# Second-tail weights in their own places, earlier exponentials, and rounded value rows from 92 on, in a hybrid encoder layer

## The chip, the cores and the metric

One core of a Trainium2 chip runs the whole layer as one program. The time is device microseconds of an execution. TensorE, VectorE, ScalarE, GpSimd and SyncE run their own instruction lists and meet at semaphores; SyncE and GpSimd here issue the DMA transfers.

## The reference, cut to what matters

```python
h = layer_norm(x)                                        # 512 tokens of 1024
z = h @ w_in + b_in                                      # Fourier | dilated q,k,v | memory q | gates
y_a, y_b, y_c = fourier(z) @ w_a, dilated(z) @ w_b, memory(z) @ w_c
merged = g0 * y_a + g1 * y_b + g2 * y_c                  # g = sigmoid(gates)
h = layer_norm(ALPHA * h + merged @ w_o)
# PEER: 8 heads, the 16 best of 128 x 128 experts per token and head
q = (h @ w_pq).reshape(n_tok, 8, 2, 64)
s1, s2 = q[:, :, 0] @ sub_keys1.T, q[:, :, 1] @ sub_keys2.T
experts, sc = top16(top16(s1) + top16(s2))               # 128 experts a token
act = softmax(sc) * gelu(sum(u_tab[experts] * h))        # 16384 rows of 1024, float32
h = layer_norm(ALPHA * h + sum(act * v_tab[experts]))
```

## The kernel before, in words

The tokens are four tiles of 128. The mixing sublayer ends in two *tails*: the first for tile 0, the second for tiles 1 to 3. A tail is a list of units made by `tail_units` and `gate_units`: gate products (`G`), branch products (`Yo`), output products (`WO`), then, after the tile's normalisation on VectorE (`first_norm`), transposes (`h1T`), queries (`Q`) and key scores (`SC`). TensorE does the units in the list's order; between the first tail's `WO` and its transposes stand the first `EARLY_NEXT` units of the second tail, two gate products. Weights come in chunks of 256 columns, mostly 1,024 KB (512 and 256 KB for two of the branches), through a ring of places: four, and three from the second tail's first chunk on, which is number `late` (45) in the list of `chunk_plan`. SyncE's `load` issues them in that order, each after the last unit that read its place.

PEER is done in two ways. For tiles 0 and 1 rows are *gathered*: GpSimd issues an indirect DMA for each of 256 pairs of a row of `u_tab` and one of `v_tab` (rings of five places), VectorE takes the dot with the token (L1630) and, `LAG` = 25 pairs later, adds the weighted value row (L1656). Constants say how many pairs VectorE does in which stage: `YO_PAIRS` and `TAIL_PAIRS` in the second tail, then `NORM_PAIRS`, `TOP_PAIRS` and `REST_PAIRS` beside the table dots, `X_PAIRS` in the scatter stage, `V_PAIRS` in the two halves of the value sums. The value rows of the pairs in the scatter stage are summed by TensorE and not VectorE, in two full-precision matmuls each (`SUMMED`).

For tiles 2 and 3 the whole table is read, *densely*: 128 rows of 128 experts. TensorE takes the dots of a table row with 256 tokens (`table_dots`, unit `S`, columns from `in_u_cols`, three places), ScalarE applies gelu. VectorE meanwhile finds the dense tiles' best keys and hands their logits to ScalarE, which takes their exponentials ahead of unit S56 (`EXP_AT`); VectorE makes shares of them after five further pairs (`SHARE_AFTER`), TensorE transposes keys and shares after S60 (`ET`). The scatter stage (`X`, 32 steps) spreads the shares over the 128 x 128 grid by one-hot matmuls whose operands VectorE makes.

Last come the value sums (`table_sums`): a table row is one matmul for each of two token tiles and two halves of 512 columns, all accumulated in PSUM. Rows 0 to 59 alternate with the dots of rows 68 to 127. From row 66 on the value table has six places, and SyncE loads a row when the row six before it is summed. Rows in `FAST` (every second one from 71 to 123) are done in three passes of rounded operands: ScalarE writes the rounded table row and activations (`high_parts`, L1205 and L1207, three rows ahead), VectorE what rounding lost (`low_parts`, L1704 and L1706, two rows ahead, in place of the table row), and TensorE adds high x low, high x high and low x high: twelve matmuls in place of four in full precision. The rounded rows have two places. VectorE's list has for each row the low parts first and then its share of pairs:

```python
            for i in range(CW):
                if CW + i + LOW_AHEAD in FAST:
                    low_parts(CW + i + LOW_AHEAD)
                pairs(v_pairs(1, i), v_pairs(1, i + 1))
```

Rows 125 to 127 (`last_sums`) end the accumulation; VectorE ends the gathered tiles' sums with a normalisation and then normalises the two dense tiles.

Of the kernel before, what the change touches and what calls it, by code (L numbers as in the profile page):

```python
# [25 lines left out]
DK = D // P  # L26
MEM = 256
CHUNK = 256
RING = 4
LATE_RING = 3  # L30
# [16 lines left out]
KEYS = 128  # L47
# [23 lines left out]
ACT_LAG = 2  # L71
YO_PAIRS, TAIL_PAIRS = 52, 62
TOP_PAIRS = 42
NORM_PAIRS = 6
REST_PAIRS = 8
SHARE_AFTER = 5
# [3 lines left out]
KEY_BITS, ROW_BITS = 7, 11  # L80
X_PAIRS = (14, 0)
V_PAIRS = (92, PAIRS_IN - TAIL_PAIRS - NORM_PAIRS - TOP_PAIRS - REST_PAIRS - sum(X_PAIRS) - 92)
# [6 lines left out]
LAST = 3  # L89
WIDE_FROM = 66  # L90
FAST = range(71, KEYS - LAST, 2)
HIGH_AHEAD, LOW_AHEAD = 3, 2
# [6 lines left out]
DOTS_UNTIL = 7  # L99
HELD, EXP_AT = 48, 56  # L100
TOP_FROM, TOP_END = 0, 56
# [13 lines left out]
EARLY_GATES = 2  # L115
EARLY_NEXT = 2

# [184 lines left out]
def chunk_plan():  # L302

    c = []
    for n in range(4):
        c.append((("kv", n), ("kT", 2 * n + 1) if n < 2 else ("vm", n - 2, 1)))
    for n in list(ZA) + list(QK):
        c.append((("in", n), ("z", 2 * n + 1)))
    for n in QC:
        c.append((("in", n), ("z", 2 * n + 1)))  # L310
    for n in VV:
        c.append((("in", n), ("v", n - VV[0], TILES - 1)))
    final = {}
    for key, _ in tail_units():
        if chunk_of(key) is not None:
            final[chunk_of(key)] = key
    c += list(final.items())
    late = next(i for i, (key, _) in enumerate(c) if key == ("in", GA[0], 1))
    out, held, loads = [], {}, {}
    for i, (key, last) in enumerate(c):  # L320
        slot = i % RING if i < late else (i - late) % LATE_RING
        loads[slot] = loads.get(slot, 0) + 1
        out.append((key, last, slot, held.get(slot), 16 * loads[slot]))
        held[slot] = last
    return out, late


def build(nc, x, mem, rel_bias, ln0_g, ln0_b, w_in, b_in, w_a, w_b, w_c, w_mem_kv, w_o,
# [11 lines left out]
    with ctx:  # L340
# [3 lines left out]
        def sem(name):  # L344
            return ctx.enter_context(nc.semaphore(name))
# [4 lines left out]
        def parts_at(name, kb, size, k):  # L350

            with nc.sbuf_tensor(f"below_{name}", [P, kb * K], F32), nc.sbuf_tensor(name, [P, size * K], F32R) as t:
# [7 lines left out]
                  for halves in ((66, 70), (130, 134), (84, 152), (60, 156))]  # L360
        v_high = parts_at("v_high", 178, 8, 2)
        v_low = parts_at("v_low", 144, 24, 2 * TAB_RING)
        a_high = parts_at("a_high", 100, 4, 4)
# [4 lines left out]
        def at(kb, size):  # L368
            return arena[:, kb * K:(kb + size) * K]
# [27 lines left out]

        slot23 = at(162, 16).rearrange("p (s k n) -> p s k n", s=2, k=DK)
        o_1 = at(146, 15).rearrange("p (k s) -> p k s", k=10)
        zT = at(106, 32).rearrange("p (t s) -> p t s", t=16)  # L400
# [69 lines left out]
        beta_out, beta_copied, bias_in = sem("beta_out"), sem("beta_copied"), sem("bias_in")  # L470
        ring_in = [sem(f"ring_in{j}") for j in range(RING)]
        full = sem("psum_full")
# [68 lines left out]
        def v_parts(e):  # L541

            j = v_turn(e)[0]
            return v_high[:, FAST.index(e) % 2, :], v_low[:, j + TAB_RING if j < TAB_RING else j - TAB_RING, :]

# [8 lines left out]
        def landed_at(n):  # L554
            return 16 * (n // ROWS + 1)

        def split_chunk(n):
# [11 lines left out]
        def _(sp):  # L569
# [3 lines left out]
            def load(i):  # L573
                key, _, slot, before, _ = chunks[i]
                what, n = key[0:2]
                if before is not None:
                    wait_full(sp, before)
                dst = slot01[:, slot] if slot < 2 else slot23[:, slot - 2]
                w = {"kv": w_mem_kv, "in": w_in, "a": w_a, "b": w_b, "c": w_c, "o": w_o, "pq": w_pq}[what]
                sp.dma_start(dst[:, 0:w.shape[2], :], w[n]).then_inc(ring_in[slot], 16)  # L580
# [13 lines left out]
            for i in range(8, 15):  # L594
# [8 lines left out]
                         ).then_inc(bias_in, 16)  # L603
            for i in range(15, len(chunks)):
                load(i)
# [68 lines left out]
        def _(pool):  # L674
# [48 lines left out]

            for p in range(PAIRS_IN):
                if p < GN * TOPK:
                    if p % TOPK == 0:
                        pool.wait_ge(expert_ready, p // TOPK // STEP_PAIR + 1)
                    u_row(*divmod(p, TOPK))
                if p >= LAG:
                    v_row(*divmod(p - LAG, TOPK))  # L730
# [3 lines left out]
        def _(pe):  # L734
# [4 lines left out]
            def chunk(key):  # L739
                _, _, slot, _, value = chunk_at[key]  # L740
                pe.wait_ge(ring_in[slot], value)
                return slot01[:, slot] if slot < 2 else slot23[:, slot - 2]

# [308 lines left out]
        def _(sca):  # L1052
# [146 lines left out]
            def high_parts(e):  # L1199

                f, (j, turn, _) = FAST.index(e), v_turn(e)
                sca.wait_ge(vt_landed[j], 16 * (turn + 1))
                if f >= 2:
                    sca.wait_ge(vt_used, FAST[f - 2] + 1)
                nc.scalar.activation(v_parts(e)[0], v_place(e), ACT.Copy).then_inc(v_high_ready, 1)  # L1205
                sca.wait_ge(regated, (e - CW) // GRP + 1)
                nc.scalar.activation(a_parts(e)[0], acts[:, act_slot(e), :], ACT.Copy).then_inc(v_high_ready, 1)  # L1207
# [645 lines left out]
```

## Time and profile before

| | |
|---|---|
| time, three runs | 1702.58, 1708.12, 1710.2 us (median 1708.12) |
| profiled execution | 1703.91 us, span 1702.1 us, mean granted clock 0.991 |
| TensorE matmul busy | 1621.9 us (95%) |
| VectorE, ScalarE, GpSimd busy | 1168.9 (69%), 258.3 (15%), 639.2 us (38%) |
| DMA | 510.55 MB, mean 300 GB/s |
| chain that ended last | TensorE 77%, DMA 11%, VectorE 8% |

Times are us from the span's start. PE is TensorE's matmul, PEld its weight load, DVE VectorE, ACT ScalarE, POOL GpSimd, SP SyncE; `L745` is line 745 of the kernel. A full-precision matmul shows as two records, so a plain row of the value sums is eight and a rounded one twelve. PEclk is the granted TensorE clock as a share of 2.4 GHz.

### The profile page before, as it was taken

To read this page: it belongs to the slowest core of one execution; us is meant where nothing else is said; L and a number is where in the kernel's file an instruction comes from. 1 tells how busy PE (TensorE), PEld (TensorE's weight loads), DVE (VectorE), ACT (ScalarE), POOL (GpSimd) and SP (SyncE) were. 2 spreads that over 40 slices of the span, in tenths; PEclk is the share of its full clock that TensorE was granted. 3 is DMA by queue.
4 is the path that set the end of the run, shared out by engine and by line. 5 is a ranking of instruction groups with operands and counts; after the bars stand their busy time and mean duration, and the time that the engine had idled before them with its cause. 6 is when DMAs were issued, how large, how long until landed. Compare 5 with 4: busy or idle time off the path is not lost.

```text
span 1702.1 us, 19051 instructions
## 1 busy us (share of the span) xinstructions
PE 1621.9 (95%) x6984; PEld 1175.4 (69%) x6984; DVE 1168.9 (69%) x2518; ACT 258.3 (15%) x540; POOL 639.2 (38%) x536
## 2 busy tenths in 40 slices
PE   8999999998999989999999889999999999999995
PEld 7788878986555675787888666666666666555563
DVE  4443158225878788999975998776866865288858
ACT  2201024202111102110102221100010010021210
POOL 2000000001574564444551234656645464255531
PEclk9999999999999999999999999999999999999998
DMA  8514300665999987989997678999999999799993
GB/s 299 205 51 132 110 32 1 211 242 191 343 390 383 385 344 290 337 315 379 378 375 248 198 222 277 410 409 409 409 410 410 405 410 404 295 385 409 401 353 141
DMA packets 153673, 510.55 MB, mean 300 GB/s; under 512 B 14520, under 2 KB 41145, under 8 KB 144965
## 3 DMA queue, kind: packets, MB, share of 16 engines
q0 software_dynamic: 74672, 271.55, 41.9%
q1 hardware_dynamic: 78908, 237.79, 37.7%
q8 instruction: 56, 0.92, 0.2%
q14 instruction: 37, 0.30, 0.0%
HBM read 497.71 MB, written 16.29 MB: 302 GB/s over the span
## 4 chain that ended last, share of the span: by engine, by line
PE 77%; DMA 11%; DVE 8%; issue 2%; ACT 1%; POOL 1%; SPq 0%; DVEq 0%; POOLq 0%; ACTq 0%
PE ps L745 76%; DMA arena<-in_u_cols_dram 5%; DMA arena<-in_v_tab_dram,experts 4%; DMA arena<-in_v_tab_dram 1%; DVE arena L1615 1%; PE ps L757 1%; DVE arena L1656 1%; DVE arena L1630 1%; DVE arena L1619 1%; DMA arena<-in_w_in_dram 1%; DVE arena L1696 1%; DVE hotg L1619 1%; DVE arena L1304 0%; POOL arena L707 0%; DVE arena L1307 0%
## 5 line engine op out<-in xcount | busy, mean ns | idle before, releaser
L745 PE MATMUL ps<-arena 128*128 128x256 f32 (+6 forms) x5536 | 1361.6, 406 | 34.8 <-DVE arena L1619 8.9
L745 PEld LDWEIGHTS ps<-arena 128*128 128x128 f32 (+2 forms) x5536 | 954.0, 187 | 416.0 <-issue 213.2
L707 POOL DMA_INDIRECT arena<-in_u_tab_dram,experts x256 | 315.6, 1233 | 665.9 <-DVE dots L1630 380.2
L719 POOL DMA_INDIRECT arena<-in_v_tab_dram,experts x256 | 313.2, 1223 | 189.5 <-DVE arena L1656 120.7
L1630 DVE CUSTOM_DVE_ANT_0 arena<-arena 128x1024 f32<-128x1024 f32 x256 | 312.5, 1223 | 64.1 <-DMA arena<-in_u_tab_dram,experts 64.0
L1656 DVE SCALAR_TENSOR_TENSOR arena<-arena,coef 128x1024 f32<-128x1024 f32 x240 | 309.4, 1289 | 65.7 <-DMA arena<-in_v_tab_dram,experts 63.6
L1057 ACT ACTIVATE arena<-ps 128x256 f32<-128x256 f32 (+2 forms) x204 | 85.0, 420 | 713.0 <-PE ps L745 645.6
L1057 ACT ACTIVATE arena<-ps,bT 128x128 f32<-128x128 f32 (+2 forms) x68 | 36.5, 537 | 297.8 <-PE ps L745 297.8
L745 PE MATMUL ps<-hT_low,w_high 128*128 128x512 f32 x160 | 63.3, 395 | 0.6 <-DVE hT_low L1356 0.6
L745 PE MATMUL ps<-hT_high,w_high 128*128 128x512 f32 x160 | 62.9, 393 | 0.0
L745 PE MATMUL ps<-hT_high,w_low 128*128 128x512 f32 x160 | 62.7, 392 | 0.0
L1704 DVE TENSOR_TENSOR v_low<-arena,v_high 128x1024 fp32r<-128x1024 f32 x27 | 33.0, 1222 | 35.5 <-ACT a_high L1207 35.5
L745 PE MATMUL ps<-v_low,a_high 128*128 128x512 f32 x108 | 50.5, 468 | 6.5 <-DVE a_low L1706 6.4
L1205 ACT ACTIVATE v_high<-arena 128x1024 fp32r<-128x1024 f32 x27 | 28.6, 1058 | 164.4 <-DMA arena<-in_v_tab_dram 129.1
L700 POOL DMA_DIRECT2D arena<-in_ln_g_dram x1 | 0.6, 550 | 126.8 <-PE ps L745 126.8
L1520 DVE MAX8 v<-arena 128x8 f32<-128x128 f32 x128 | 27.6, 275 | 26.8 <-ACT arena L1057 26.8
L1412 DVE CUSTOM_DVE_ANT_0 arena<-ps,arena 128x512 f32<-128x512 f32 (+1 forms) x32 | 16.6, 555 | 39.9 <-PE ps L745 39.8
L757 PE MATMUL ps<-ident,arena 128*128 128x128 f32 x208 | 29.9, 296 | 14.1 <-DVE arena L1307 8.2
L745 PE MATMUL ps<-v_high,a_low 128*128 128x512 f32 x108 | 42.8, 397 | 0.0
L745 PE MATMUL ps<-v_high,a_high 128*128 128x512 f32 x108 | 42.7, 395 | 0.0
L1474 DVE TENSOR_TENSOR arena<-arena,ps 128x128 f32<-128x128 f32 (+1 forms) x32 | 13.3, 416 | 40.4 <-PE ps L745 28.2
L1615 DVE TENSOR_TENSOR arena<-iota_x,keyT 128x2048 f16<-128x2048 f16 x32 | 39.0, 1217 | 0.1
(146 smaller groups left out, 934.8 us busy)
## 6 DMA issues: line engine op xcount, KB each, us to landing
arena<-in_u_cols_dram SPq DMA_DIRECT2D x128, 512.0 KB, 6.8
arena<-in_v_tab_dram SPq DMA_DIRECT2D x128, 512.0 KB, 6.8
arena<-in_w_in_dram SPq DMA_DIRECT2D x37, 1024.0 KB, 5.8
arena<-in_w_o_dram SPq DMA_DIRECT2D x8, 1024.0 KB, 7.7
arena<-in_w_pq_dram SPq DMA_DIRECT2D x8, 1024.0 KB, 7.3
gates_kept<-arena SPq DMA_DIRECT2D x16, 512.0 KB, 3.5
arena<-gates_kept SPq DMA_DIRECT2D x8, 1024.0 KB, 10.3
beta_copies<-beta_rows SPq DMA_DIRECT2D x1, 4608.0 KB
```

The source lines that it names most:

```text
L707: nc.gpsimd.indirect_dma_start(out=u_ring[:, n % ROWS, :], out_offset=None, in_=u_tab[0], in_offset=bass.IndirectOffsetOnAxis(ap=experts[: ...
L719: nc.gpsimd.indirect_dma_start(out=v_ring[:, n % ROWS, :], out_offset=None, in_=v_tab[0], in_offset=bass.IndirectOffsetOnAxis(ap=experts[: ...
L745: return nc.tensor.matmul(dst, lhsT, rhs, start=start, stop=stop, skip_group_check=True)
L757: last = nc.tensor.transpose(bank(key, n * P, (n + 1) * P), src, ident[:])
L1057: nc.scalar.activation(dst, src, func, **kw).then_inc(done, 1)
L1205: nc.scalar.activation(v_parts(e)[0], v_place(e), ACT.Copy).then_inc(v_high_ready, 1)
L1520: c.add(nc.vector.max(v12[:, i, x, top], src))
L1615: c.link(nc.vector.tensor_tensor(hots[:, b % 2].rearrange("p g x e t -> p (g x) e t"), iota_x[:].unsqueeze(1).broadcast_to([P, n, KEYS, BI ...
L1619: last = nc.vector.tensor_tensor(hotg[b % 2][:, g], hots[:, b % 2, g, 0].unsqueeze(1).broadcast_to([P, 2, KEYS, BI]), gateT[:, b * BT // B ...
L1630: nc.vector.tensor_tensor_reduce(row, row, h[:, GATHER[s // HEADS], :], 1.0, 0.0, ALU.mult, ALU.add, dots[:, s % 2, k:k + 1]).then_inc(u_u ...
L1656: nc.vector.scalar_tensor_tensor(out=y_acc, in0=row, scalar=by, in1=y_acc, op0=ALU.mult, op1=ALU.add).then_inc(v_used, 1)
L1704: nc.vector.tensor_tensor(v_l, v_place(e), v_h.bitcast(F32), ALU.subtract).then_inc(v_low_ready, 1)
```

## The change

Five things change. (1) The first two chunks of the second tail get two places of their own (`EXTRA`), in memory that the value rows' ring uses later; SyncE loads them ahead of the first tail's last four chunks (the `WO` weights), and GpSimd waits, before pair 25 and so before its first value row, for the units that read them. `EARLY_NEXT` is 1: one gate unit of the second tail stands before the transposes and not two. (2) The pair counts: 2 more pairs in the second tail, 5 more beside the table dots, 5 fewer in the scatter stage, 2 fewer in the last half of the value sums. (3) The exponentials stand ahead of S51 and not S56. (4) `FAST` has every second row from 71 to 91 and every row from 92 to 124: 44 and not 27. (5) The rounded rows from 92 on have four places.

```diff
-YO_PAIRS, TAIL_PAIRS = 52, 62
+YO_PAIRS, TAIL_PAIRS = 54, 64
-REST_PAIRS = 8
+REST_PAIRS = 13
-X_PAIRS = (14, 0)
+X_PAIRS = (9, 0)
-FAST = range(71, KEYS - LAST, 2)
+DENSE_FROM = 92
+FAST = list(range(71, DENSE_FROM, 2)) + list(range(DENSE_FROM, KEYS - LAST))
+SPARSE = FAST.index(DENSE_FROM)
+HIGH_PLACES = 4
-HELD, EXP_AT = 48, 56
+HELD, EXP_AT = 48, 51
-EARLY_NEXT = 2
+EARLY_NEXT = 1
+EXTRA = 2
...
+    held = {RING + j: ("S0", PAIRS - 1) for j in range(EXTRA)}
     for i, (key, last) in enumerate(c):
-        slot = i % RING if i < late else (i - late) % LATE_RING
+        if i < late:
+            slot = i % RING
+        elif i < late + EXTRA:
+            slot = RING + i - late
+        else:
+            slot = (i - late - 1) % LATE_RING
...
+        v_high_wide = [parts_at(f"v_high_wide{kb}", kb, 8, 2) for kb in (40, 48)]
...
+        slot45 = at(124, 16).rearrange("p (s k n) -> p s k n", s=2, k=DK)
...
-            return v_high[:, FAST.index(e) % 2, :], v_low[:, j + TAB_RING if j < TAB_RING else j - TAB_RING, :]
+            f = FAST.index(e)
+            high = v_high[:, f % 2, :] if f < SPARSE else v_high_wide[(f - SPARSE) % HIGH_PLACES // 2][:, (f - SPARSE) % 2, :]
+            return high, v_low[:, j + TAB_RING if j < TAB_RING else j - TAB_RING, :]
...
-            for i in range(15, len(chunks)):
+            for i in range(15, late - 4):
+                load(i)
+            for i in range(EXTRA):
+                load(late + i)
+            for i in list(range(late - 4, late)) + list(range(late + EXTRA, len(chunks))):
                 load(i)
...
             for p in range(PAIRS_IN):
+                if p == LAG:
+                    for i in range(EXTRA):
+                        wait_full(pool, chunks[late + i][1])
...
-                if f >= 2:
+                if 2 <= f < SPARSE:
                     sca.wait_ge(vt_used, FAST[f - 2] + 1)
+                elif f >= SPARSE:
+                    sca.wait_ge(vt_used, FAST[f - HIGH_PLACES] + 1)
```

## Rows read from the trace of the kernel before

**Rows 1.** Timeline of TensorE, 286 to 420 us (start, us, instruction, xcount [idle before])

```profile
367.97 14.05 PE L745 MATMUL ps<-arena 128*128 128x256 f32 x64 [0.75 <-issue]
...
387.08 12.24 PE L745 MATMUL ps<-arena 128*128 128x384 f32 x32 [5.05 <-DMA arena<-in_w_in_dram]
...
399.16 1.04 PE L757 MATMUL ps<-ident,arena 128*128 128x128 f32 x8
```

**Rows 2.** Timeline of TensorE, 640 to 715 us: one query unit, 128x384

```profile
653.75 5.43 PE L745 MATMUL ps<-arena 128*128 128x384 f32 x16
```

**Rows 3.** Busy by window: us, PE, PEld, DVE, ACT, POOL (x), PEclk, DMA share, GB/s

```profile
361.00:368.00 7.00, 6.25 (x57) 6.08 (x55) 2.23 (x8) 1.10 (x3) 0.00 (x0) 1.00 0.96 308
...
387.00:399.00 12.00, 11.92 (x32) 6.94 (x33) 0.85 (x1) 0.58 (x1) 0.00 (x0) 0.86 0.34 144
```

**Rows 4.** Timeline of SyncE's DMA issues, 295 to 475 us

```profile
356.45 0.33 SPq L580 DMA_DIRECT2D arena<-in_w_c_dram  x1
...
361.00 6.58 SPq L580 DMA_DIRECT2D arena<-in_w_o_dram  x4
...
382.06 0.33 SPq L580 DMA_DIRECT2D arena<-in_w_in_dram  x1
```

**Rows 5.** Timeline of VectorE, 355 to 470 us: end of the first tile's normalisation

```profile
386.57 1.28 DVE L1307 SCALAR_TENSOR_TENSOR arena<-arena,rs 128x1024 f32<-128x1024 f32 x1
```

**Rows 6.** Timeline of VectorE, 840 to 950 us: logits, stall, transposes

```profile
872.09 0.42 DVE L1591 TENSOR_TENSOR gate<-best 128x256 f32<-128x256 f32 x1
...
883.10 1.27 DVE L1656 SCALAR_TENSOR_TENSOR arena<-arena,coef 128x1024 f32<-128x1024 f32 x1
...
899.74 0.42 DVE L1599 TENSOR_REDUCE gate_sum<-gate 128x16 f32<-128x256 f32 x1 [15.36 <-ACT gate L1226]
...
914.99 0.49 DVE L1491 CAST keyT<-ps 128x128 f16<-128x128 f32 x2 [7.02 <-PE ps L757]
```

**Rows 7.** Busy time by window: the scatter stage

```profile
926.00:1044.00 118.00, 100.37 (x625) 77.50 (x623) 108.57 (x151) 24.73 (x52) 34.13 (x26) 1.00 0.68 202
```

**Rows 8.** Timeline of TensorE, 1380 to 1702 us: rows of the value sums

```profile
1531.74 3.59 PE L745 MATMUL ps<-arena 128*128 128x512 f32 x8
...
1537.91 3.59 PE L745 MATMUL ps<-arena 128*128 128x512 f32 x8
...
1556.51 0.50 PE L745 MATMUL ps<-v_low,a_high 128*128 128x512 f32 x1 [2.47 <-DVE a_low L1706]
...
1600.33 0.50 PE L745 MATMUL ps<-v_low,a_high 128*128 128x512 f32 x1 [1.67 <-DVE a_low L1706]
...
1671.02 13.89 PE L745 MATMUL ps<-arena 128*128 128x512 f32 x32
```

**Rows 9.** Busy time by window: the value sums after row 71

```profile
1498.00:1565.00 67.00, 64.53 (x202) 38.78 (x203) 58.87 (x77) 15.11 (x23) 43.70 (x36) 0.97 1.00 394
...
1565.00:1603.00 38.00, 34.10 (x112) 20.30 (x111) 31.91 (x43) 6.82 (x10) 17.37 (x15) 1.00 1.03 410
...
1603.00:1671.00 68.00, 68.00 (x222) 41.61 (x221) 44.52 (x47) 15.54 (x22) 30.80 (x21) 1.00 0.95 347
```

**Rows 10.** Timeline of VectorE, 1655 to 1703 us: the last two weighings

```profile
1673.79 2.67 DVE L1656 SCALAR_TENSOR_TENSOR arena<-arena,coef 128x1024 f32<-128x1024 f32 x2 [1.84 <-DMA arena<-in_v_tab_dram,experts]
```

**Rows 11.** Groups by line and shape (busy us, mean ns | idle before, releaser)

```profile
L1630 DVE CUSTOM_DVE_ANT_0 arena<-arena 128x1024 f32<-128x1024 f32 x256 | 312.5, 1223 | 64.1 <-DMA arena<-in_u_tab_dram,experts 64.0
...
L1656 DVE SCALAR_TENSOR_TENSOR arena<-arena,coef 128x1024 f32<-128x1024 f32 x240 | 309.4, 1289 | 65.7 <-DMA arena<-in_v_tab_dram,experts 63.6
...
L1704 DVE TENSOR_TENSOR v_low<-arena,v_high 128x1024 fp32r<-128x1024 f32 x27 | 33.0, 1222 | 35.5 <-ACT a_high L1207 35.5
...
L1706 DVE TENSOR_TENSOR a_low<-arena,a_high 128x256 fp32r<-128x256 f32 x27 | 11.2, 416 | 0.0
```

**Rows 12.** Timeline of ScalarE, 850 to 950 us: the 50th dots (S50) taken

```profile
878.97 0.38 ACT L1057 ACTIVATE arena<-ps 128x256 f32<-128x256 f32 x1 [3.07 <-PE ps L745]
```

**Rows 13.** Waits from 692 to 926 us (total us, times, longest)

```profile
PEld ps L745 <- DMA arena<-in_u_cols_dram: 13.8, 18, 1.8
```

More of the change, by code:

```diff
@@ L318, in chunk_plan @@
     late = next(i for i, (key, _) in enumerate(c) if key == ("in", GA[0], 1))
-    out, held, loads = [], {}, {}
+    out, loads = [], {}
+    held = {RING + j: ("S0", PAIRS - 1) for j in range(EXTRA)}
     for i, (key, last) in enumerate(c):
-        slot = i % RING if i < late else (i - late) % LATE_RING
+        if i < late:
[4 more added lines that the diff above has]
+            slot = (i - late - 1) % LATE_RING
         loads[slot] = loads.get(slot, 0) + 1
@@ L470, in build @@
         beta_out, beta_copied, bias_in = sem("beta_out"), sem("beta_copied"), sem("bias_in")
-        ring_in = [sem(f"ring_in{j}") for j in range(RING)]
+        ring_in = [sem(f"ring_in{j}") for j in range(RING + EXTRA)]
         full = sem("psum_full")
@@ L555, in landed_at, with ring_place @@
             return 16 * (n // ROWS + 1)
+        def ring_place(slot):
+            return (slot01, slot23, slot45)[slot // 2][:, slot % 2]
         def split_chunk(n):
@@ L577, in load @@
                     wait_full(sp, before)
-                dst = slot01[:, slot] if slot < 2 else slot23[:, slot - 2]
+                dst = ring_place(slot)
                 w = {"kv": w_mem_kv, "in": w_in, "a": w_a, "b": w_b, "c": w_c, "o": w_o, "pq": w_pq}[what]
@@ L741, in chunk @@
                 pe.wait_ge(ring_in[slot], value)
-                return slot01[:, slot] if slot < 2 else slot23[:, slot - 2]
+                return ring_place(slot)
             def mm(dst, lhsT, rhs, start, stop):
```

## The prediction

> **What bounds the kernel now.** I read the timeline of TensorE first, to find where it is not back to back, then the other engines at those places. Three places touch the change.
>
> First, between the two tails. After the first tail's last product (four `WO` units, 14.05 us) TensorE waits 5.05 us for a weight chunk, and the two gate units behind it take 12.24 us, where a unit of this shape takes 5.43 us elsewhere [rows 1, 2]: 1.4 us more than two of those, at a mean granted clock of 0.86 over those 12 us, part of them at 1.2 and not 2.4 GHz [rows 3]: the wait also cost speed after it. The reason is in SyncE's queue: that chunk's load is issued at 382.06, when `WO` ends and frees its slot [rows 4]. VectorE's normalisation, which the transposes at 399.16 need, was over at 387.85 [rows 5].
>
> Second, around the end of the table dots. VectorE has its logits at 872.51, then stands 15.36 us until ScalarE's exponentials, does three pairs, and stands 7.02 us more for the transposes [rows 6]. In the scatter stage it is the other way round: VectorE is busy 108.57 of 118 us, TensorE 100.37 [rows 7]. VectorE sets the pace there.
>
> Third, the value sums after row 71. A plain row (four full-precision matmuls) and a rounded one (twelve passes) alternate with a period of 6.17 us, of which the plain row has about 3.45 (the last four take 13.89) and the rounded 2.72 [rows 8]. But TensorE is not always the bound: from the rounded row at 1556.51 (row 89) to that at 1600.33 (row 101) twelve rows took 43.82 us, 3.65 each instead of 3.09, while DMA moved 410 GB/s [rows 8, 9]. From 1603 to 1671 TensorE is busy all 68 us and DMA has come down to 347 GB/s [rows 9]. At the very end VectorE waits for gathered rows, and its last weighing ends at 1676.46; 25.6 us of work on VectorE, then the store, follow [rows 10].
>
> **The change part by part**, against the profiled execution (span 1702.1 us, 1703.9 us in all; the median of the three timed runs is 1708.1, 4.2 above it).
>
> *Weights in their own places.* The chunk for the second tail's first gates is loaded before the `WO` weights, so the 5.05 us go. Only one gate unit is left ahead of the transposes: 382.06 + 5.4 = 387.5, then the transposes wait for the normalisation until about 388, not 399.2. The second gate unit, 5.3 us, comes later. Net: 399.2 - 388.0 - 5.3 = -5.8 us. What is late next is the normalisation, by 0.4 us, inside this sum. GpSimd's new wait, ahead of its 26th pair, has all its later gathers behind it, and VectorE behind those; it asks for units that TensorE does before VectorE's first weighted unit of this tail, and the 26th pair comes six such units later, so I put it at 0.
>
> Against it: two loads of 1,024 KB now stand in SyncE's queue between the one at 356.45 and the four `WO` loads from 361.00 [rows 4]. In 361 to 368 DMA moved 308 GB/s at a busy share of 0.96 [rows 3]. 2.10 MB at 308 GB/s are 6.8 us, 2.3 more than the 4.55 us between those issues; at the 410 GB/s of later stages 5.1 us, 0.6 more. I take 1.5, ends 0 and 3. The Trainium skill (DMA: Bandwidth & Descriptors, section "Queues, rings and completion order") says that each DMA engine takes one ring's descriptors in ring order. By that rule the `WO` weights can't overtake the two loads and the upper value holds; were they shared out evenly it would be near 0. No row here decides.
>
> The two extra pairs in the second tail are hidden: VectorE starts on its pairs 11 us earlier, TensorE goes on 6 us earlier, so VectorE gains 5 us and two pairs cost 2 x (1.22 + 1.29) = 5.0 us [rows 11]. Without that cover they would cost those 5 us.
>
> *Exponentials at the 51st dots.* ScalarE takes the dots before it at 878.97 [rows 12], so the exponentials come near 880, 7 us after the logits and before VectorE's fifth pair ends at 884.37 [rows 6]. The stall of 15.36 us goes and five more pairs, 5 x 2.5 = 12.5 us, go into it. VectorE still waits for the same transposes at 914.99: nothing gained or lost on VectorE. But the gathers of five pairs (5.2 MB) now run beside the last eight or nine dots. Earlier dots, beside gathers, waited 13.8 us in 18 waits for their table columns [rows 13]; over the 53 dots before 886.7 that is 0.26 us each, so 8 of them +2 us, ends 0 and 4.
>
> *Scatter stage.* Five dots fewer on VectorE: 5 x 1.22 = -6.1 us [rows 11]; TensorE also loses five weighings and stays below VectorE. I take -6, ends -6.5 and -4.5 (VectorE has about 9 us of waits there, some of which may stay).
>
> Front together: -5.8 + 1.5 + 2 - 6 = -8.3.
>
> *Rows 92 to 124 in three passes.* 17 rows go from 3.45 to 2.72 us on TensorE: -12.4 if nothing else bounds. VectorE gets 17 more low parts at 1.22 + 0.42 = 1.64 us, +27.9 us [rows 11]; ScalarE's high parts go with them, and it is far from busy. The stretch splits where the gathers for dots end (about row 100).
> Up to there DMA bounds, so faster rows alone give nothing. The two pairs moved to the second tail are four transfers of 512 KB, 2.1 MB less: 5.1 us at 410 GB/s. VectorE, 58.87 of 67 us and then 31.91 of 38 us busy [rows 9], gets about eight more low parts, 13 us, into 14 us of idle time. That cover is thin; I take -3, ends -5 and +6.
> From row 101 to the end of row 124, before: 1600.33 to 1671.02 + 3.45 = 74.1 us [rows 8]. After: TensorE 24 x 2.72 = 65.3; VectorE 24 x 1.64 + 20 x 1.29 = 65.2; DMA (24 rows and 25 gathers of 0.524 MB) 25.7 MB at 410 GB/s, 62.7. Three bounds within 3 us of each other don't run without waits; I take 68, so -6, ends -8.8 and 0.
> At the end VectorE has low parts up to row 124, where they stopped at 123 and a plain row gave it 3.45 us of lead; five weighings, up to 4 us of gather waits as now [rows 10], and the same closing work follow. I put +3, ends 0 and 5.
> Rear: -3 - 6 + 3 = -6.
>
> The Trainium skill (the same page, section "Specifications") gives about 358 GB/s as the limit of HBM for one core. By it the last part would take 71.8 us and not 68, and the whole change 4 us less. The trace does not agree: 410 GB/s over 38 us [rows 9].
>
> Sum: -8.3 - 6 = -14.3 us: 1702.1 to 1687.8 in the span, 1689.6 in all; against the median 1708.1, **1693.8 us**, told as 1694.
>
> **The rivals.**
> 1. *The rear gives nothing.* Value table, gathers, ScalarE, VectorE and TensorE form one loop over six places, and every row now passes all of it; each gathered row that is late delays a low part behind it. For: the idle of 2.47 and 1.67 us ahead of rounded rows [rows 8] is this. Against: from 1603 on TensorE has none. Rear 0, front -8.3 or -5: 1700 to 1703.
> 2. *VectorE becomes the bound, slower.* Place: rows 92 to 124. It decides as soon as VectorE's time for a row, 1.64 + 0.86 x 1.29 = 2.75 us without a wait, is above TensorE's 2.72, so it is on the edge already, and it holds in full if VectorE's waits (8 + 6 us in rows 71 to 101, 23.5 us after [rows 9]) stay as they are. Then its +27.9 less the two pairs' 5.0 stand at the end: +22.9 - 8.3 = +14.6, 1723 us. Against: most of those waits are for rows that TensorE had not yet freed, and vanish when VectorE is late.
> 3. *All of TensorE's gain shows:* rear -12.4, front -8.3 to -11.5: 1684 to 1687.
> 4. *The moved exponentials don't do what they should:* if the logits come later than the 50th dots' end by more than the present 7 us lead, ScalarE, which also empties the dots' banks, holds up TensorE by the excess. A few us; 1697.
>
> **How the numbers follow.** Forecast 0.57 (its own range 1687 to 1700), rival 1 0.20, rival 2 0.09, rival 3 0.10, rival 4 0.04. Less than 0.5%, 8.5 us, can't be told from no change here. Faster than 1699.6: 0.54 of the forecast's, all of rival 3, a little of rivals 1 and 4: 0.70. Slower than 1716.7: 0.08 of rival 2 and 0.01 of the rest: 0.09. The same: 0.21. Range 1683 to 1710: below it -25, the sum of most favourable ends; above it rival 2's upper half and runs like the highest of the three.
>
> **What would show it.** Right: TensorE without a wait between `WO` and the transposes, these at about 388 + 1.5; no 15 us wait of VectorE on the exponentials; a scatter stage near 112 us; rows 101 to 124 in some 68 us. Wrong: waits for `WO` weights over 3 us, dots much slower than 3.5 us between 880 and 915, or TensorE waiting at most rows from 92 on for low parts, with VectorE near fully busy and its last weighing more than 10 us behind row 124. A lower granted clock after such waits would add to it; the one in the tail cost 1.4 us.

## The result and the profile after

The changed kernel took 1689.32 us (median of four runs, 1687.46 to 1690.04) against 1707.66 us before (four runs, 1702.58 to 1710.2): a ratio of 0.9892 with a 95% interval from 0.9877 to 0.9907. The forecast was 1694 us, faster, with a range from 1683 to 1710. The profiled execution took 1689.09 us (span 1687.3, mean granted clock 0.989). So between the two profiles there are 14.8 us (1702.1 - 1687.3), and between the medians 18.3: the profiled execution of before was 3.8 us quicker than its median, that of after stands at its own. In which stage a slower execution of the kernel before loses the 3.5 us between these two figures no trace shows.

The whole in one table, starts read from TensorE's timelines of the two profiles (us from the span's start; for the scatter stage it is the end of its last matmul; the last column is the stage's length after minus before):

```
stage ends with                                before     after    length, difference
second tail's first WO unit                     586.82    585.18    -1.6
first table dots (S0)                           692.30    690.17    -0.5
transposes of keys and shares                   914.46    914.26    +1.9
scatter stage's last matmul                    1042.73   1036.03    -6.5
row 71 of the value sums                       1497.95   1491.24     0.0
row 101                                        1600.33   1591.56    -2.1
row 125                                        1674.45   1657.02    -8.7
end of the span                                1702.1    1687.3     +2.6
```

Between the tails, TensorE's timeline (start, us, instruction, xcount [idle before]), where [rows 1] showed 5.05 us of waiting and transposes at 399.16:

```profile
359.73 7.31 PE L770 MATMUL ps<-arena 128*128 128x128 f32 x64
370.74 20.93 PE L770 MATMUL ps<-arena 128*128 128x256 f32 x80 [3.71 <-DMA arena<-in_w_o_dram]
392.39 1.09 PE L782 MATMUL ps<-ident,arena 128*128 128x128 f32 x8 [0.72 <-DVE arena L1334]
```

The wait for the gate chunk has gone, the transposes come 6.8 us earlier, and a new wait stands ahead of the `WO` products: TensorE waits 3.71 us for their weights. SyncE's issues (as in [rows 4]) and the windows (as in [rows 3]) show why:

```profile
357.61 0.43 SPq L598 DMA_DIRECT2D arena<-in_w_in_dram  x1
358.09 0.43 SPq L598 DMA_DIRECT2D arena<-in_w_pq_dram  x1
360.81 6.58 SPq L598 DMA_DIRECT2D arena<-in_w_o_dram  x4
```

```profile
361.00:368.00 7.00, 6.04 (x55) 5.84 (x53) 2.23 (x8) 0.98 (x3) 0.00 (x0) 1.00 1.00 414
368.00:387.00 19.00, 16.26 (x67) 13.80 (x68) 2.97 (x7) 0.00 (x0) 0.00 (x0) 0.91 0.77 300
```

DMA is full from 361 to 368 (share 1.00, 414 GB/s, where it moved 308 before), and in the window of the `WO` products the granted clock is 0.91 on the mean: after its wait TensorE ran for a while at 1.2 and not 2.4 GHz. The loads land in the order of their issue: the gate chunk 8.1 us after 357.61, the next 10.1 us after 358.09, and the first `WO` chunk 9.9 us after 360.81, at 370.7, just before TensorE goes on. (The second of the two early chunks is not one of the second tail, as the change was described: `in_w_pq` holds the first tail's first query weights, which stand next in the list.)

Around the exponentials, ScalarE's and VectorE's timelines, to be set against [rows 6, 12]:

```profile
877.60 0.42 ACT L1253 ACTIVATE gate<-gate 128x256 f32<-128x256 f32 x1
```

```profile
882.27 1.28 DVE L1683 SCALAR_TENSOR_TENSOR arena<-arena,coef 128x1024 f32<-128x1024 f32 x1 [0.81 <-DMA arena<-in_v_tab_dram,experts]
883.48 0.42 DVE L1626 TENSOR_REDUCE gate_sum<-gate 128x16 f32<-128x256 f32 x1
...
913.42 1.28 DVE L1683 SCALAR_TENSOR_TENSOR arena<-arena,coef 128x1024 f32<-128x1024 f32 x1 [0.52 <-DMA arena<-in_v_tab_dram,experts]
914.79 0.49 DVE L1518 CAST keyT<-ps 128x128 f16<-128x128 f32 x2
```

The exponentials come at 877.60, the shares follow the fifth pair with no wait, and eight pairs fill the time up to the transposes at 914.79. Windows of the last dots, of the scatter stage ([rows 7]) and of the value sums after row 71 ([rows 9]):

```profile
872.00:915.00 43.00, 40.56 (x185) 33.83 (x185) 32.26 (x44) 10.95 (x22) 31.67 (x28) 1.00 1.02 407
926.00:1038.00 112.00, 91.45 (x605) 73.95 (x603) 102.97 (x140) 23.53 (x46) 21.53 (x16) 1.00 0.60 181
...
1491.00:1558.00 67.00, 65.16 (x213) 39.71 (x212) 58.93 (x78) 18.59 (x28) 43.03 (x36) 1.00 1.01 396
1558.00:1592.00 34.00, 28.30 (x110) 21.32 (x111) 33.93 (x47) 12.68 (x20) 18.43 (x12) 0.95 1.03 408
1592.00:1657.00 65.00, 65.00 (x288) 53.77 (x287) 60.81 (x71) 29.36 (x43) 37.84 (x20) 1.00 0.98 366
```

From 1558 to 1592 (rows 92 to 100) two things are full at once: VectorE with 33.93 of 34 us and DMA at 408 GB/s. TensorE stands 5.7 us there (the first of the waits listed below begins 0.9 us before the window). From row 101 on TensorE is busy 65 of 65 us. TensorE's waits in the stretch from 1558 to 1592 (us in total, times, longest), and VectorE's last low parts and weighings ([rows 10]):

```profile
PE ps L770 <- DVE a_low L1733: 6.5, 7, 1.9
```

```profile
1649.95 1.28 DVE L1683 SCALAR_TENSOR_TENSOR arena<-arena,coef 128x1024 f32<-128x1024 f32 x1
1651.15 1.22 DVE L1731 TENSOR_TENSOR v_low<-arena,v_high_wide 128x1024 fp32r<-128x1024 f32 x1
1652.28 0.42 DVE L1733 TENSOR_TENSOR a_low<-arena,a_high 128x256 fp32r<-128x256 f32 x1
1652.62 6.84 DVE L1683 SCALAR_TENSOR_TENSOR arena<-arena,coef 128x1024 f32<-128x1024 f32 x5
1660.33 1.28 DVE L1683 SCALAR_TENSOR_TENSOR arena<-arena,coef 128x1024 f32<-128x1024 f32 x1 [0.87 <-DMA arena<-in_v_tab_dram,experts]
```

### The profile page after: what moved, and what is told of

The parts are those of the page before. It is cut to its first block, busy times and chain, and to the rows that moved or that the text cites. A ratio compares the mean times of both kernels' runs of the same rounds, so it can differ in the third digit from the quotient of the medians.

```text
span 1687.3 us, 19227 instructions
## 1 busy us (share of the span) xinstructions
PE 1601.8 (95%) x7032; PEld 1183.3 (70%) x7032; DVE 1198.7 (71%) x2557; ACT 280.0 (17%) x569; POOL 653.1 (39%) x536
## 4 chain that ended last, share of the span: by engine, by line
PE 75%; DMA 12%; DVE 9%; issue 2%; ACT 1%; POOL 0%; SPq 0%; POOLq 0%; DVEq 0%; ACTq 0%
PE ps L770 74%; DMA arena<-in_u_cols_dram 6%; DMA arena<-in_v_tab_dram,experts 3%; DVE arena L1642 1%; DMA arena<-in_v_tab_dram 1%; DMA arena<-in_w_mem_kv_dram 1%; DVE arena L1683 1%; DVE arena L1657 1%; PE ps L782 1%; DVE arena L1723 1%; DVE arena L1646 1%; DVE hotg L1646 1%; DMA arena<-in_w_o_dram 1%; DVE arena L1331 1%; DVE arena L1334 0%
## 5 line engine op out<-in xcount | busy, mean ns | idle before, releaser
L770 PE MATMUL ps<-arena 128*128 128x256 f32 (+6 forms) x5380 | 1290.4, 401 | 32.8 <-DVE arena L1646 9.2
L770 PEld LDWEIGHTS ps<-arena 128*128 128x128 f32 (+2 forms) x5380 | 922.8, 187 | 384.2 <-issue 180.7
L741 POOL DMA_INDIRECT arena<-in_v_tab_dram,experts x256 | 321.8, 1257 | 167.0 <-DVE arena L1683 106.9
L770 PE MATMUL ps<-v_low,a_high 128*128 128x512 f32 x176 | 73.4, 417 | 7.5 <-DVE a_low L1733 7.4
L770 PE MATMUL ps<-v_high_wide,a_high 128*128 128x512 f32 x132 | 52.1, 395 | 0.0
L770 PE MATMUL ps<-v_high_wide,a_low 128*128 128x512 f32 x132 | 52.1, 394 | 0.0
L770 PEld LDWEIGHTS ps<-v_low,a_high 128*128 128x128 f32 x176 | 33.5, 190 | 21.2 <-DVE a_low L1733 13.0
L1232 ACT ACTIVATE v_high_wide<-arena 128x1024 fp32r<-128x1024 f32 x33 | 35.0, 1061 | 59.0 <-DMA arena<-in_v_tab_dram 38.1
L1731 DVE TENSOR_TENSOR v_low<-arena,v_high_wide 128x1024 fp32r<-128x1024 f32 x33 | 40.3, 1220 | 3.8 <-ACT a_high L1234 3.8
L770 PE MATMUL ps<-hotg,arena 128*128 128x128 f16 x256 | 32.9, 299 | 9.2 <-DVE hotg L1646 9.2
```

The source lines that it names most:

```text
L741: nc.gpsimd.indirect_dma_start(out=v_ring[:, n % ROWS, :], out_offset=None, in_=v_tab[0], in_offset=bass.IndirectOffsetOnAxis(ap=experts[: ...
L770: return nc.tensor.matmul(dst, lhsT, rhs, start=start, stop=stop, skip_group_check=True)
L1731: nc.vector.tensor_tensor(v_l, v_place(e), v_h.bitcast(F32), ALU.subtract).then_inc(v_low_ready, 1)
```

## The experiments

Each kernel is the changed one with the edits named, timed beside the kernel before on the same chip. Ratios are to that kernel before, medians in us; half an interval is some 2.5 us, so a difference of two kernels is uncertain by some 3.5. No run separates the four places of the rounded rows from the rounding, or the weights' own places from the gate unit that moved with them.

| kernel | median | ratio, 95% interval |
|---|---|---|
| the change | 1689.32 | 0.9892 [0.9877, 0.9907] |
| `WO` weights first | 1685.47 | 0.9872 [0.9855, 0.9889] |
| exponentials at 56 | 1690.87 | 0.9900 [0.9883, 0.9917] |
| every second row to the end | 1693.25 | 0.9921 [0.9904, 0.9939] |
| five pairs back in the scatter stage | 1694.72 | 0.9930 [0.9913, 0.9947] |
| weights' places undone, 54 pairs | 1695.90 | 0.9933 [0.9919, 0.9948] |
| own places, 52 pairs | 1695.81 | 0.9932 [0.9919, 0.9946] |
| weights' places undone, 52 pairs | 1699.03 | 0.9947 [0.9933, 0.9962] |
| `WO` first, rounded from 100 | 1683.80 | 0.9866 [0.9850, 0.9883] |
| `WO` first, 96 pairs in the first half | 1680.49 | 0.9842 [0.9828, 0.9855] |
| the same, rounded from 84 | 1682.96 | 0.9858 [0.9836, 0.9880] |
| `WO` first, 100 pairs in the first half | 1673.65 | 0.9802 [0.9785, 0.9820] |

**The `WO` weights first.**

```diff
-            for i in range(15, late - 4):
-                load(i)
-            for i in range(EXTRA):
-                load(late + i)
-            for i in list(range(late - 4, late)) + list(range(late + EXTRA, len(chunks))):
+            for i in range(15, len(chunks)):
                 load(i)
```

> The changed kernel, with the two early chunks of the second tail loaded behind the first tail's four WO chunks and not ahead of them. Theory (the chunks stand in the WO weights' way in the one queue): TensorE's 3.71 us wait for WO weights goes, and with it the slow first WO products (15.8 us for 14.1); the two chunks, issued near 368, still land before 382. So 4 to 5 us faster than the changed kernel, about 1684.5 us beside its 1689.1. Rival (the WO weights are late because the first tail as a whole is limited by DMA, or the two chunks now land after WO ends): the wait stays or moves behind WO, within 1 us of the changed kernel.

Measured: 1685.47 us, 3.9 below the change (3.4 by the ratios). TensorE's timeline of this kernel:

```profile
359.77 6.97 PE L766 MATMUL ps<-arena 128*128 128x128 f32 x61
367.50 19.21 PE L766 MATMUL ps<-arena 128*128 128x256 f32 x80 [0.75 <-issue]
387.43 1.09 PE L778 MATMUL ps<-ident,arena 128*128 128x128 f32 x8 [0.72 <-DVE arena L1330]
```

The 3.71 us wait is gone, the same 80 matmuls take 19.21 and not 20.93 us, and the transposes come 4.96 us earlier than in the change: 3.24 from the later start and 1.72 from the clock. The two chunks, issued behind, are still there in time. In this kernel the first `WO` chunk lands 4.7 us after its issue at 360.52. The theory holds in the place itself; in the total the two intervals overlap. By the first dots (S0) 2.2 of the 5.0 us are left in these two profiles, 687.94 against 690.17: 2.7 us went behind the wait ahead of the second tail's transposes, in a lower clock that differs from one execution to the next (last section).

**The exponentials back at the 56th dots.**

```diff
-HELD, EXP_AT = 48, 51
+HELD, EXP_AT = 48, 56
```

> The changed kernel with the dense exponentials back ahead of S56; pair counts as changed. Theory (the earlier exponentials make the room for the five moved pairs): VectorE waits some 12 to 15 us for them, makes its eight pairs after 898 beside DMA that is full, is late for the transposes and the first one-hots, and the scatter stage starts 3 to 6 us later: 1692 to 1695 us. Rival (the pairs would have fitted into the rest of VectorE's idle time): within 1 us of the changed kernel's 1689.

Measured: 1690.87 us, 1.5 above the change, less than the intervals can tell; the theory had said more and falls. The profiled execution is 4.6 us longer than that of the change, but 4.3 of them were lost before the first dots (S0 at 694.46 against 690.17), ahead of what the edit touches. VectorE's timeline has the stall again, and TensorE's has the dots behind the transposes:

```profile
885.74 1.28 DVE L1683 SCALAR_TENSOR_TENSOR arena<-arena,coef 128x1024 f32<-128x1024 f32 x1
901.26 0.42 DVE L1626 TENSOR_REDUCE gate_sum<-gate 128x16 f32<-128x256 f32 x1 [14.25 <-ACT gate L1253]
...
903.49 1.28 DVE L1683 SCALAR_TENSOR_TENSOR arena<-arena,coef 128x1024 f32<-128x1024 f32 x1
904.69 1.22 DVE L1657 CUSTOM_DVE_ANT_0 arena<-arena 128x1024 f32<-128x1024 f32 x1
905.83 0.08 DVE L1657 DVE_READ_ACCUMULATOR2_ANT dots<- 128x1 f32 x1
905.83 1.32 DVE L1683 SCALAR_TENSOR_TENSOR arena<-arena,coef 128x1024 f32<-128x1024 f32 x1
...
923.71 0.48 DVE L1518 CAST keyT<-ps 128x128 f16<-128x128 f32 x2
```

```profile
918.59 0.38 PE L782 MATMUL ps<-ident,keys_of 128*128 128x128 f32 x2
...
919.24 12.41 PE L770 MATMUL ps<-arena 128*128 128x256 f32 x64
```

During these 14.25 us the gathers go on until their five places are full, so behind the stall pairs run back to back at 2.3 us each (903.49 to 905.83), while in the change they wait for rows (31.2 us from 882.27 to 913.42 for eight, with DMA at 407 GB/s). That wins back a part: VectorE takes the transposes 5.1 us after TensorE began them (918.59 and 923.71), in the change 0.5 us after (914.26 and 914.79). The rest stays hidden because TensorE is not waiting for VectorE yet: it does the last three units of dots between the transposes and the first scatter matmul, 11.0 us in both kernels. From the first dots to the transposes both take 224.1 us, and from the first scatter matmul to the last 110.7 and 110.8. The move of the exponentials itself gives next to nothing: the stall was free, in part because rows were fetched during it and in part because nothing waited behind it.

**Every second row rounded, to the end.**

```diff
-FAST = list(range(71, DENSE_FROM, 2)) + list(range(DENSE_FROM, KEYS - LAST))
-SPARSE = FAST.index(DENSE_FROM)
+FAST = list(range(71, KEYS - LAST, 2))
+SPARSE = len(FAST)
```

> The changed kernel with only every second row from 71 to 123 rounded, in two places, as before; all else changed. Theory (rows 101 to 124 are bound by TensorE, 8.7 us shorter with rounding, less 2.7 at the end where VectorE is later; rows 71 to 101 gain from the two moved pairs alone): 5 to 6 us slower than the changed kernel, about 1694.5. Rival (VectorE bounds, and 28 us of low parts are a load): the same or faster.

Measured: 1693.25 us, 3.9 above the change (5.0 by the ratios). Windows of this kernel:

```profile
1558.00:1592.00 34.00, 31.03 (x96) 18.70 (x95) 28.96 (x39) 5.87 (x10) 16.11 (x13) 0.95 1.03 409
1592.00:1668.00 76.00, 76.00 (x242) 45.36 (x241) 48.24 (x51) 15.53 (x22) 26.07 (x20) 1.00 0.87 321
```

In the profiles row 71 to 101 takes 98.2 us without and 100.3 with the added rounded rows, 101 to 125 takes 74.1 and 65.5, the end behind row 125 27.5 and 30.2. So the rounding is worth +2.1 - 8.7 + 2.7 = -3.9 us in the profiles, as much as between the medians. Four other kernels with the change's work in rows 71 to 101 take 99.0 to 99.8 us there, so the 2.1 may be as little as 0.8. And the fall from 102.4 before to 98.2 here is what the two pairs fewer give: 4.2 us.

**Five pairs back in the scatter stage.**

```diff
-REST_PAIRS = 13
+REST_PAIRS = 8
-X_PAIRS = (9, 0)
+X_PAIRS = (14, 0)
```

> Edit: five pairs of dots go back from the stretch before the exponentials to the stage that adds the value rows (8 and 14 pairs instead of 13 and 9); all else is as changed. Theory (a pair in the adding stage costs more than a pair beside the dots): in the changed kernel's profile the adding stage is 6.7 us shorter than before and the stage of the dots 2.1 us longer, so this kernel is 4 to 5 us slower than the changed one, about 1693.5 to 1694.5 us, with the adding stage back at about 142 to 143 us in its profile. Rival (the adding stage got shorter for another reason, such as where its copies fall): equal to the changed kernel within 1.5 us, and the adding stage stays near 136 us.

Measured: 1694.72 us, 5.4 above the change. The stage's window in this kernel:

```profile
925.00:1041.00 116.00, 99.92 (x622) 77.06 (x620) 107.25 (x150) 24.09 (x49) 33.73 (x26) 1.00 0.67 201
```

From the first scatter matmul to the last it takes 116.8 us (110.7 in the change), and the dots before it 222.4 (224.1): +6.0 - 1.7. The 1.7 can't be told from none: the kernel with every second row rounded has all pairs of the change beside its dots and took 222.4 us too. The theory holds for the stage that adds the rows; the medians are a little above its upper end.

**The tail, in a square of four.** Weights' places undone, with the two extra pairs left where they are:

```diff
-EARLY_NEXT = 1
-EXTRA = 2
+EARLY_NEXT = 2
+EXTRA = 0
-            slot = (i - late - 1) % LATE_RING
+            slot = (i - late) % LATE_RING
```

> The changed kernel with the second tail's first weights in the old ring, two gate units ahead of the transposes, no wait on GpSimd; pair counts as changed. Theory by the two traces (the stall of 5 us only moved to the WO weights): 1.5 to 2.5 us slower than the changed kernel, plus up to 3 where the two extra pairs lose their cover: 1691 to 1694. Rival (the prediction's term, -5.8 + 1.5): 4.3 us slower or more, with the pairs' cover intact.

The two pairs undone, with the weights in places of their own:

```diff
-YO_PAIRS, TAIL_PAIRS = 54, 64
+YO_PAIRS, TAIL_PAIRS = 52, 62
```

> Edit: the second tail does 52 and 62 pairs instead of 54 and 64, so two pairs go back to the last half; the weights stay in places of their own. Theory (the two extra pairs lie beside TensorE's work in the second tail, and a plain row of the last half is worth one pair at its end): 2 pairs fewer in the second tail give back 0 to 1 us there, and two more in the last half cost up to 2 x 3.4 = 6.8 us if the half is bound by its rows, so about 1690 to 1695 us. Rival (the two pairs are not covered in the second tail, 5 us, as the version with the old second-tail weights hinted): this one is 1 to 5 us faster than the changed kernel, 1684 to 1688 us.

Both undone:

> Edit: the tail change undone as a whole, the weights' places and loads as before and 52 and 62 pairs; only the moved exponentials, the shift of five pairs and the rounded passes remain. With the version that undid the weights alone at 1695.9 us: theory (that version lost 6.6 us because its two extra pairs had lost their cover) expects this one 3 to 5 us faster than it, 1691 to 1693 us, if the two pairs cost little in the last half. Rival (the weights' places alone are worth 6 us, the pairs nothing): equal to it within 1.5 us, 1694.5 to 1697.5 us.

Measured: 1695.90, 1695.81 and 1699.03 us. The first loss is larger than its theory and its rival had it, the second kernel is 0.8 us above its theory's upper end, and the third above both. In the medians the two pairs help even with the old weights, by 3.1 us, which the intervals can't tell from none.

| medians, us | 54 and 64 pairs | 52 and 62 pairs |
|---|---|---|
| own places | 1689.3 | 1695.8 |
| places as before | 1695.9 | 1699.0 |

Each part is worth 6.5 us beside the other and 3.1 to 3.2 without it (6.9 and 2.5 by the ratios). The 3.4 us between them are less than their uncertainty (some 5 us, since four kernels enter it); what speaks for a cover that is lost is the timeline. With weights' places undone and 54 pairs TensorE's and VectorE's timelines have

```profile
386.82 13.17 PE L770 MATMUL ps<-arena 128*128 128x384 f32 x32 [4.97 <-DMA arena<-in_w_in_dram]
399.82 1.04 PE L782 MATMUL ps<-ident,arena 128*128 128x128 f32 x8
...
588.96 43.37 PE L770 MATMUL ps<-arena 128*128 128x256 f32 x192 [2.76 <-issue]
639.29 1.97 PE L782 MATMUL ps<-ident,arena 128*128 128x128 f32 x8 [6.97 <-DVE arena L1334]
```

```profile
587.24 0.56 DVE L1503 TENSOR_TENSOR arena<-arena 128x384 f32<-128x384 f32 x1
587.72 0.55 DVE L1501 TENSOR_TENSOR arena<-arena,ps 128x384 f32<-128x384 f32 x1
588.30 0.56 DVE L1503 TENSOR_TENSOR arena<-arena 128x384 f32<-128x384 f32 x1
```

With 52 pairs it is 587.65, 41.68 and a wait of 1.28 in the place of 588.96, 43.37 and 2.76, and VectorE waits for TensorE ahead of the last two columns:

```profile
586.40 0.56 DVE L1501 TENSOR_TENSOR arena<-arena,ps 128x384 f32<-128x384 f32 x1 [1.43 <-PE ps L770]
586.99 0.56 DVE L1503 TENSOR_TENSOR arena<-arena 128x384 f32<-128x384 f32 x1
```

So VectorE, with two pairs more and no earlier start, is the later one there and holds up the `WO` products. Read by stages, the profiles part what the medians mix:

```
us, from the profiles                  own, 54   own, 52   before, 54   before, 52
first dots (S0) begin at                690.17    689.49       699.13       693.12
from row 71 to the end of the span       196.0     201.4        194.9        201.5
```

Behind row 71 the two pairs fewer give 5.4 and 6.5 us. In the tail the two pairs more cost 0.7 us with own places and 6.0 without: 1.3 of the later start of `WO`, 1.7 of the lower clock in its products, and 3.0 from the transposes on, again of a lower clock. How much of these 3.0 is the pairs' doing stays open: from 615 to 660 the granted clock is 0.81 on the mean in this profile, 0.92 in the change and with both undone, but 0.85 with the `WO` weights first too, where the pairs have their cover. The cover is thus worth 2.3 to 5.3 us. Open, too, is why the kernel with own places and 52 pairs takes 227.0 us from the first dots to the transposes, where the others take 221.7 to 224.6.

**Which resource holds rows 92 to 100.** Four kernels, all with the `WO` weights first. Rounded from row 100 on only:

```diff
-DENSE_FROM = 92
+DENSE_FROM = 100
```

> Edit: the two extra loads issued behind the four weights of the first tail (as in the version at 1685.5 us), and the rounded passes on every row only from row 100 instead of 92. Theory (from row 92 to 100 VectorE is the bound, busy 33.93 of 34 us in the stretch at 1558 us of the changed kernel, so four rows more or fewer in rounded passes there change little, and later ones that are not prepared so early spare VectorE): equal to that version or up to 2 us faster, 1683.5 to 1686 us. Rival (every rounded row gives its 0.7 us of TensorE wherever it stands): 4 x 0.7 = 2.8 us slower, about 1688.3 us.

96 pairs in the first half of the value sums, four fewer in the last:

```diff
-V_PAIRS = (92, PAIRS_IN - TAIL_PAIRS - NORM_PAIRS - TOP_PAIRS - REST_PAIRS - sum(X_PAIRS) - 92)
+V_PAIRS = (96, PAIRS_IN - TAIL_PAIRS - NORM_PAIRS - TOP_PAIRS - REST_PAIRS - sum(X_PAIRS) - 96)
```

> Edit: the two extra loads behind the four weights of the first tail, and the first half of the value sums does 96 pairs instead of 92, the last half four fewer. In the version at 1683.8 us VectorE stands 13 + 25 + 15 us between 1395 and 1487 us, where DMA moves 359 GB/s; after that, up to row 101, DMA moves 395 to 409 GB/s and TensorE is short of work. Theory (rows 71 to 100 are set by the pairs, their gathers and VectorE's low parts, and a pair there costs 3.3 us, as the two pairs put back into the last half showed with 6.5 us): rows 71 to 101 get 4 to 7 us shorter, down to TensorE's own time (15 x (3.45 + 2.72) = 92.6 us for the alternating rows, a little less with the rounded ones from 92 on), and the total is 1677 to 1681 us. Rival (TensorE or the table rows' loads set that stretch, and what the two pairs cost was something else): 1684 to 1686 us, equal to the version with the loads behind alone.

The same with 100 and not 96 pairs:

> Edit: as the version with 96 pairs in the first half, but 100 there and eight fewer in the last half. Theory: rows 71 to 101 are at TensorE's own time of 90 to 92 us already with four fewer, so four more give 0 to 3 us, through the end behind row 125 where fewer pairs are left, while the first half, which moves 410 GB/s for most of its time, may give 1 to 2 us back: within 2 us of the version with 96. Rival (pairs are worth 3.3 us each throughout): another 10 us or more. Rival on the other side (the first half is bound by DMA, and each pair there costs 2 x 0.524 MB at 410 GB/s = 2.6 us): 1685 us or more.

And 96 pairs with `DENSE_FROM = 84`:

> Edit: as the version with 96 pairs in the first half, and every row in rounded passes from row 84 instead of 92. Theory (VectorE sets the rows up to 101 once its low parts double): four more rounded rows save TensorE 4 x 0.73 = 2.9 us and cost VectorE 4 x 1.64 = 6.6 us; with four pairs (10 us of VectorE) gone there is room for them, so 0 to 3 us faster than the version with 96. Rival (VectorE is still full from row 84 to 101): 1 to 4 us slower than it.

Measured: 1683.80, 1680.49, 1673.65 and 1682.96 us. Windows over rows 92 to 100, one fence for each kernel: `WO` first alone, rounded from 100, 96 pairs, 100 pairs.

```profile
1555.00:1588.00 33.00, 26.82 (x109) 19.91 (x110) 32.68 (x45) 12.56 (x19) 16.83 (x12) 1.00 1.03 409
```

```profile
1552.00:1586.00 34.00, 30.51 (x97) 18.80 (x96) 29.23 (x40) 10.59 (x16) 16.55 (x12) 0.95 1.03 409
```

```profile
1557.00:1585.00 28.00, 25.39 (x109) 19.97 (x108) 26.57 (x35) 12.30 (x18) 10.77 (x7) 1.00 1.03 408
```

```profile
1555.20:1579.70 24.50, 24.50 (x109) 20.28 (x108) 24.30 (x31) 12.41 (x19) 12.46 (x7) 1.00 1.00 380
```

Read the last figure, GB/s, and the third busy time, VectorE's. With rows 92 to 99 half plain again VectorE has 5 us free, and the nine rows take 33.2 us for 32.8: DMA at 409 GB/s holds them, whatever the passes. With four pairs fewer they take 28 us, with eight fewer 24.5 us, nine times 2.72: TensorE's own time, at 380 GB/s. My expectation's range, 1683.5 to 1686, held and its rival's 1688.3 did not, but it named VectorE as the holder; VectorE is full only beside DMA. The pairs' bytes set the stretch, and the first half of the value sums had room for them: in the change VectorE waits there 28.0 us in two waits at the re-gating line and 15.3 for its first low part, and from 1390 to 1491 DMA moves 362 GB/s (410 with 100 pairs). The room is not quite free: with 96 and with 100 pairs row 71 comes 459.8 and 459.7 us behind the scatter stage's last matmul, not 455.4 as with `WO` first alone, with a new wait of TensorE for a table row of 2.6 to 2.7 us near 1464.

For the 96 pairs the theory's range, 1677 to 1681, held. From 96 to 100 it had expected no more than 3 us; the medians differ by 6.8, between that and the first rival's 10, the profiled spans by 3.5, with 3.9 from row 71 to 101. Rounding from row 84 was no gain (2.5 us above 96 pairs, intervals overlapping): from row 84 to 101 it takes 52.6 us, for 52.8 with 96 pairs and rounding from 92, since the same bytes hold both at 408 GB/s; VectorE is full there too, 52.93 of 53 us. With 100 pairs TensorE is busy from row 71 to 125 with 0.3 us of waits for low parts. This version, 1673.65 us, beats both kernels: 15.7 us below the change and 34 below the kernel before it (ratio 0.9802).

## Why the prediction held, and where its terms were off

The sum was -14.3 us on the profiled execution, and the two profiles differ by 14.8. Most of the 4.7 us between 1694 and 1689.3 come from another place: I took the sum off the median of three, and so assumed that the profiled execution of the next kernel would stand 4.2 us under its median as this one did. It stood 0.2 under it. And that the sum itself came so close is luck in part: the front, to the end of the scatter stage, gave 6.7 us where I had 8.3, and the rear 8.1 where I had 6, two misses that cancel. Of my signs of being wrong, one came true, a wait for `WO` weights over 3 us, and another in rows 92 to 100, where TensorE waits at most rows for low parts and VectorE is full.

*Weights in their own places, -5.8, and `WO` loads late, +1.5.* The first was right: with the `WO` loads first, transposes come at 387.43, where I had worked out 388. The second was mis-sized. Its ends were 0 and 3; the `WO` products start 2.77 us later than in the kernel before (370.74 for 367.97) and 3.24 later than with `WO` first, at the upper end or just beyond, and 1.72 us of lower clock in the products come on top: 5.0 us against `WO` first. So the tail gave 2.1 us by the first dots (692.30 to 690.17) and not 4.3. I had named that clock as a risk and given it no place in the sum, though [rows 3] showed 1.4 us of it after just such a wait. By the ring-order rule of the Trainium skill (DMA: Bandwidth & Descriptors, "Queues, rings and completion order") the upper value of my range was to hold, and the trace agrees: the loads land in the order of issue, DMA is full, and the wait vanishes when only that order is changed.

*Two extra pairs covered.* With own places they cost 0.7 us in the tail, without them 3.0 to 6.0, so the cover is 2.3 to 5.3 us where I had 5.0. What the two pairs give from row 71 to 101 is 4.2 us of the 5.1 that I had with every second row rounded (102.4 to 98.2), and 2.8 with the rounding of the change (103.2 to 100.3); with that rounding they give 1.9 more up to row 125, which I had not counted.

*Exponentials, 0 on VectorE, +2 on the dots.* The first was right: undone, they cost 1.5 us, not told from none. The stall had been free. The second is neither borne out nor refuted: the dots got 1.9 us longer, but with the same pairs beside them they took 222.4 us in one kernel and 224.1 in the change. What I expected of the experiment was further off than the prediction, which had said that VectorE waits for the same transposes anyway.

*Scatter stage, -6.* -6.5, and +6.0 when undone.

*Rows 71 to 101, -3.* -2.1, the sum of -4.2 from the pairs and some +2.1 from low parts that fill VectorE to the brim; I had put eight more of them there, and the trace has six (21 for 15). The reason given, that DMA bounds there and faster rows alone give nothing, is shown for rows 92 to 100 by the version rounded from row 100.

*Rows 101 to 124, -6.* -8.7: the most favourable end of my range. I had put three bounds within 3 us of each other, VectorE's at 65.2 us, and allowed 2.7 for waits among them. VectorE's was too high: it adds the durations 1.22, 0.42 and 1.29, but the starts in the rows from 1649.95 stand only 1.13, 0.34 and 1.20 us apart, since each instruction begins before the one ahead of it has ended. The trace has 22 and 23 low parts and 23 weighings from row 101 to 125: 66.2 us by durations, 60.3 by starts, and VectorE was busy 60.81 of 65. DMA's bound was too high as well: 366 GB/s over 65 us are 23.8 MB and not 25.7. TensorE ran 65.00 of 65 us. Of the rear's terms this one was off most, by 2.7 us; and a part of its gain hangs on the two pairs, since with 52 pairs in the second tail these rows take 67.3 and 68.3 us.

*The end, +3.* +2.6.

Of the rivals, the first (the rear gives nothing) and the second (VectorE the bound from row 92 to 124) fall with row 101 to 125. The second did come true in rows 92 to 100, where TensorE waits 6.5 us for low parts, but DMA would have held those rows without it. The third gave 1684 to 1687: the rear gave -8.1 and not -12.4. The fourth did not show: exponentials at 877.60, no wait of VectorE behind them.

## What to carry to other kernels

Before moving an instruction to take away a stall, ask what goes on during the stall and whether anything waits behind it: if transfers go on and nothing waits, it may be free. Here a load put ahead of others in a queue was paid by those behind it (3.2 us), and the engine that waited paid again in clock (1.7 us); put it behind if it is not needed first. And when one stretch is held by bytes, look for another in which the same work finds DMA below its best: eight pairs moved so took 11.8 us off, where the whole change had taken 18.3.

## What the runs showed of the hardware

DMA moved 408 to 410 GB/s into one core over whole stages, indirect gathers among the transfers, and nine rows of TensorE's work took 33 us at that figure with rounded rows and with half of them plain alike. A VectorE instruction of 1.22 us was followed 1.13 us after its start by the next: sums of durations overstate what VectorE needs, here by a tenth. And the granted clock after the same 7 us wait in the second tail differs between executions: the versions with `WO` first, rounded from row 92 and from row 100, have the same instructions up to there, and from the transposes to the first dots one takes 59.1 us and the other 56.3. These are the windows of the two (the third number from the end is PEclk), so a difference of some 3 us between two profiles behind such a wait need not come from the kernels:

```profile
615.00:660.00 45.00, 36.20 (x140) 24.20 (x140) 32.37 (x72) 7.14 (x16) 18.30 (x16) 0.85 0.71 267
```

```profile
615.00:660.00 45.00, 36.07 (x159) 24.34 (x157) 34.87 (x86) 7.53 (x17) 18.60 (x16) 0.92 0.73 279
```
